# Attention over two heads at a time, with value products and denominators in column tiles of the array

## The chip, the cores and the metric

The kernel runs as one program on the 8 cores of one Trainium2 chip. The metric is the device time in microseconds (us) of the slowest core. Engines are called as in the profile: PE is TensorE (matmul; PEld its weight loads), DVE VectorE, ACT ScalarE, POOL GpSimd, SP the engine that issues most DMAs.

## What is computed

One inference step of a layer with attention and a linear recurrence side by side. The prompt has 4 sequences of 8192 tokens, width 1024; two cores share one, each with 8 blocks of 512 query tokens, and each core also decodes 4 short sequences of 16 tokens against a cache of 2048. The part that matters:

```
q: 8 heads x (64 + 32 rotary);  k: per head 64 from the latent + 32 rotary, shared by the heads;  v: 8 heads x 64
s = (q . k) * 96**-0.5, masked by chunks of 64 tokens: a key counts if its chunk is not later than the query's
o = softmax(s) @ v
x = x + concat(o, o_rg) @ w_out          # o_rg: the RG-LRU group
x = x + (gelu(conv(up_a)) * conv(up_b)) @ w_ffn_down     # ConvFFN, width 2816
```

The softmax is computed without a maximum: exp of the scores, the value products, the sum of the exps (the denominator), and a division at the end.

## The kernel before

Each engine's instructions are written as several threads, generators that yield a priority after each item: for PE they are X (transposes of the input), K (keys, values, decode attention), Q (queries), R (recurrence), S (scores, `A_qk_mm`), V (values, `A_av_mm`), F (output projection and ConvFFN). `plan` simulates the threads with a cost for each instruction (`Stand`) and fixes one static order for each engine: among the items that are ready it takes the one of lowest priority. The same planner hands out the 8 PSUM banks of 512 columns through `banks.take`: a matmul item names its options (`ONE`: one of banks 4 to 7; `TWO`: the pair 0, 1 or the pair 2, 3) and gets the one that has been free longest; the instructions that free it become waits.

Attention runs in 8 stages k, one for each block of 512 queries, against 8k+8 tiles of 128 keys; the FFN of stage k-1 and the projections of later blocks are interleaved by priority. For each head h and each two key tiles u (lines 1547 to 1626):
- S: two matmuls write scores, 128 keys by 512 queries each, into a pair of banks (lines 1556, 1557). The weights are a key tile in `KX` (64 rows of the head's own part, 64 rows of the rotary part), the moving operand is `QT` of the head.
- ACT: one exp over both, 128x1024, into one of three `PT` buffers (line 1567). On the last four key tiles the width falls in steps of 128 and DVE zeroes the masked corner (line 1586).
- V: two matmuls (lines 1623, 1624) whose weights are a tile of `VS`, 128 keys by 128 columns: 64 columns of values and 64 columns of ones, so that half of the accumulator's partitions get the product and the other half the denominator. One bank accumulates over all key tiles of a head; the next head takes another bank and waits only for the head before the last.
- After a head: ACT copies the product rows into `OSB` (line 1578), DVE the denominator rows into `DEN` (line 1596); after two heads DVE takes the reciprocal (line 1601) and multiplies into `OT` (line 1606), from which F's output projection reads (line 1795).

SP loads the operands (lines 1527 to 1545) in chunks of 1024 keys of one head, three DMAs each: `KX` from kn_s and kr2_s, `VS` from vs_s. The K thread writes those scratch tensors: `VX` (128 keys, 8 heads, 64 values and 64 ones) is filled half by DVE (line 889) and half by ACT (line 745) and stored by SP (line 696). POOL sets the ones at the start (for the first block to a flag that is 0 on cores whose sequence begins with padding) and again after the first block.

Other matmuls that the prediction reads: the up-projection (line 1817), the recurrence's gate (line 1481), and in the decode part the scores of new keys, with 64 columns of weights (lines 1089 to 1091), and their value product, with 64 rows (line 1095). Lines 1877 and 1882 are DVE's convolution passes of the FFN, line 1396 a pass over 512 columns in SBUF.

Of the kernel before, what the change touches and what calls it, by code (L numbers as in the profile page):

```python
# [17 lines left out]
NH = 8  # L18
# [97 lines left out]
class Stand:  # L116
# [22 lines left out]
    def matmul(self, out, lhsT, rhs, start, stop):  # L139
        return self.op(max(0.06, nfree(rhs) / 2400.0 + 0.003), 0.17)  # L140
# [71 lines left out]
def plan(programs, banks):  # L212
# [50 lines left out]
    while True:  # L263
# [44 lines left out]
def build_program():  # L308
# [60 lines left out]
    vs_s = dscr("vs_s", [NH, 128, NTILE, 128])  # L369
# [36 lines left out]
    VX = [sb("VX%d" % i, [128, 8, 128], BF16) for i in range(2)]  # L406
# [16 lines left out]
    PT = [sb("PT%d" % i, [128, 1024], BF16) for i in range(3)]  # L423
    KX = [sb("KX%d" % i, [128, 1024], BF16) for i in range(3)]
    VS = [sb("VS%d" % i, [128, 8, 128], BF16) for i in range(3)]
# [22 lines left out]
    def sig(name, slots=0):  # L448
# [5 lines left out]
    TWO = [(0, 1), (2, 3)]  # L454

# [6 lines left out]
                                    (("kn", 3), ("kr", 3), ("vs", 3), ("wf", 5), ("xm", 2))]  # L462
# [23 lines left out]

    def vx_ones(i):
        return VX[i][:].rearrange("p (a b) d -> p a (b d)", b=2)[:, :, 64:192]

# [13 lines left out]
    def C_gp(q):  # L503
# [27 lines left out]
        for i in range(2):  # L531
            q.e.memset(vx_ones(i), 1.0)
            i_ = q.e.memset(VX[i][0:1, 0, 0:1], 0.0)
        i_.then_inc(*C_pool.mark("v1"))
        q.wait_ge(*C_pool.at("v1"))
        for i in range(2):
            i_ = q.e.tensor_scalar(out=vx_ones(i), in0=vx_ones(i), scalar1=FLAG, scalar2=1.0, op0=ALU.mult,
                                   op1=ALU.mult)
# [125 lines left out]
    def K_sp(q):  # L664
        for b in range(NBLK):
# [25 lines left out]
            for s in range(4):  # L691
                t = 4 * b + s
                if t == 4:
                    q.wait_ge(*K_pool.at("one"))
                q.wait_ge(*K_act.at("vx", t))
                q.e.dma_start(out=vs_s[:, :, t, :].rearrange("h p d -> p h d"),
                              in_=VX[t % 2][:]).then_inc(*W_vs.mark(t))
                yield at_p(b, 0.7 + 0.05 * s)
# [20 lines left out]
    def K_scalar(q):  # L719
        for b in range(NBLK + 1):  # L720
# [47 lines left out]
    def K_gp(q):  # L768
        q.wait_ge(*C_pool.at("v"))
        for b in range(NBLK + 1):  # L770
# [48 lines left out]
            if b == 0:  # L819
                q.wait_ge(*K_pe.at("ho", 0))  # L820
                q.wait_ge(*W_vs.at(2))
                q.wait_ge(*W_vs.at(3))
                q.e.memset(CKVB[:, :, 256:257], 1.0)
                for i in range(2):
                    i_ = q.e.memset(vx_ones(i), 1.0)
                i_.then_inc(*K_pool.mark("one"))
# [17 lines left out]
    def K_vec(q):  # L844
# [3 lines left out]
        for b in range(NBLK + 1):  # L848
# [32 lines left out]
            for s in range(4):  # L881
                t = 4 * b + s
                base = VX[t % 2][:].rearrange("p (a b) d -> p a (b d)", b=2)
                if t >= 2:
                    q.wait_ge(*W_vs.at(t - 2))
                else:
                    q.wait_ge(*C_pool.at("v"))
                q.wait_ge(*K_pe.at("v", t))
                q.e.tensor_copy(out=base[:, :, 0:64],
                                in_=PS[banks.of("v", t)].rearrange("p (a b d) -> p a b d", a=4, b=2)[:, :, 0, :]  # L890
                                ).then_inc(*K_dve.mark("vx", t))
# [72 lines left out]
    def K_mm(q):  # L964
        q.wait_ge(*L_win.at(7))
        for b in range(NBLK):
# [37 lines left out]
            for s in range(4):  # L1004
                t = 4 * b + s
                p = banks.take(q, ("v", t), o, [(K_act, ("vx", t))])
# [104 lines left out]
    def last_pair(k):  # L1111
        return 4 * k + 3

# [27 lines left out]
    def Q_vec(q):  # L1141
        for k, s, t in q_tiles():
# [13 lines left out]
            for h in range(8):  # L1156
                if k:
                    q.wait_ge(*A_qk.at("s", k - 1, h, last_pair(k - 1)))
# [5 lines left out]
    def Q_mm(q):  # L1164
        q.wait_ge(*L_wq.at(2))
        for k in range(NOWN):
# [19 lines left out]
            for h in range(8):  # L1186
                if k:
                    q.wait_ge(*A_qk.at("s", k - 1, h, last_pair(k - 1)))
# [327 lines left out]
    def a_prio(k, h, u):  # L1516
        return k + (h + u / (4.0 * k + 4.0)) / 8.0

    ACH = [(k, h, c) for k in range(NOWN) for h in range(8) for c in range(k + 1)]
    AI = {x: i for i, x in enumerate(ACH)}  # L1520
    APR = [(k, h, u) for k in range(NOWN) for h in range(8) for u in range(4 * k + 4)]

    def a_parts(k, u):
        j = 2 * u - (8 * k + 4)
        return [(512 - 128 * max(0, j + x), 128 * max(0, j + x)) for x in range(2)]

    def A_sp(q):
        for i, (k, h, c) in enumerate(ACH):
            p = h // 2
            if i >= 3:  # L1530
                k3, h3, c3 = ACH[i - 3]
                q.wait_ge(*A_qk.at("s", k3, h3, 4 * c3 + 3))
            q.wait_ge(*W_kn.at(8 * c + p))
            q.wait_ge(*W_kn.at(8 * c + 4 + p))
            q.e.dma_start(out=KX[i % 3][0:64, :], in_=kn_s[h * 64:(h + 1) * 64, c * 1024:(c + 1) * 1024]
                          ).then_inc(*L_kn.mark(i))
            q.wait_ge(*W_krs.at(2 * c + 1))
            q.e.dma_start(out=KX[i % 3][64:128, :], in_=kr2_s[:, c * 1024:(c + 1) * 1024]).then_inc(*L_kr.mark(i))
            yield a_prio(k, h, 4 * c - 4)
            if i >= 3:  # L1540
                q.wait_ge(*A_av.at("v", k3, h3, 4 * c3 + 3))
            q.wait_ge(*W_vs.at(8 * c + 6))
            q.wait_ge(*W_vs.at(8 * c + 7))
            q.e.dma_start(out=VS[i % 3][:], in_=vs_s[h, :, c * 8:c * 8 + 8, :]).then_inc(*L_vs.mark(i))
            yield a_prio(k, h, 4 * c - 4)

    def A_qk_mm(q):
        for k, h, u in APR:
            i = AI[k, h, u // 4]
            (n0, l0), (n1, l1) = a_parts(k, u)  # L1550
            q.wait_ge(*L_kn.at(i))
            q.wait_ge(*L_kr.at(i))
            q.wait_ge(*Q_dve.at("qt", k, h))
            p = banks.take(q, ("s", k, h, u), TWO, [(A_act, ("p", k, h, u))])
            tt = 2 * u % 8
            q.e.matmul(PSP[p][:, 0:n0], KX[i % 3][:, tt * 128:(tt + 1) * 128], QT[:, h, l0:512], start=True, stop=True)  # L1556
            q.e.matmul(PSP[p][:, n0:n0 + n1], KX[i % 3][:, (tt + 1) * 128:(tt + 2) * 128], QT[:, h, l1:512],  # L1557
                       start=True, stop=True).then_inc(*A_qk.mark("s", k, h, u))
            yield a_prio(k, h, u)

    def A_scalar(q):
        for m, (k, h, u) in enumerate(APR):
            (n0, l0), (n1, l1) = a_parts(k, u)
            if m >= 3:
                q.wait_ge(*A_av.at("v", *APR[m - 3]))
            q.wait_ge(*A_qk.at("s", k, h, u))
            q.e.activation(out=PT[m % 3][:, 0:n0 + n1], in_=PSP[banks.of("s", k, h, u)][:, 0:n0 + n1], func=AF.Exp,  # L1567
                           scale=SCALE).then_inc(*A_act.mark("p", k, h, u))
            yield a_prio(k, h, u)

    def Ae_scalar(q):
        for k in range(NOWN):
            for h in range(8):
                r = slice(64 * (h % 2), 64 * (h % 2) + 64)
                if 8 * k + h >= 2:
                    q.wait_ge(*A_dve.at("ot", (8 * k + h - 2) // 8, (8 * k + h - 2) % 8 // 2))
                q.wait_ge(*A_av.at("v", k, h, last_pair(k)))
                q.e.copy(out=OSB[r, :], in_=PS[banks.of("acc", k, h)][r, :]).then_inc(*A_act.mark("o", k, h))
                yield a_prio(k, h + 1, 0)

    def A_vec(q):
        for m, (k, h, u) in enumerate(APR):
            (n0, l0), (n1, l1) = a_parts(k, u)
            if u >= 4 * k + 2:
                q.wait_ge(*A_act.at("p", k, h, u))
                q.e.memset(PT[m % 3][64:128, 0:2 * n0].rearrange("p (a n) -> p a n", a=2)[:, :, 0:64],
                           0.0).then_inc(*A_dve.mark("m", k, h, u))
                yield a_prio(k, h, u)

    def Ae_vec(q):  # L1590
        for k in range(NOWN):
            for h in range(8):
                r = slice(64 * (h % 2), 64 * (h % 2) + 64)
                z = slice(64 - 64 * (h % 2), 128 - 64 * (h % 2))
                q.wait_ge(*A_act.at("o", k, h))
                q.e.tensor_scalar(out=DEN[r, :], in0=PS[banks.of("acc", k, h)][z, :], scalar1=1e-30, scalar2=None,
                                  op0=ALU.add).then_inc(*A_dve.mark("den", k, h))
                yield a_prio(k, h + 1, 0)
                if h % 2:
                    q.wait_ge(*A_dve.at("den", k, h))  # L1600
# [914 lines left out]
```

## Time and profile before

| | |
|---|---|
| median of 3 runs | 3232.34 us (3227.34 to 3242.29) |
| the profiled execution | 3231.79 us |
| its span, slowest core (core 4) | 3230.8 us (cores 3202.2 to 3230.8) |
| PE busy | 2678.7 us, 83% of the span, 13540 matmuls recorded |
| ACT, DVE, POOL busy | 2165.7, 1973.4, 710.9 us |
| HBM read and written | 546.69 and 86.59 MB |

The span runs from the first to the last instruction of a core. A matmul's recorded duration includes its latency (a 512-column matmul lasts 0.38 us by itself while the next one starts after 0.22), so spacing is read from starts; a few per cent of the matmuls have no record, while weight loads all have one. In a timeline, neighbouring instructions of one line are merged into one row with their count (x8).

### The profile page before, as it was taken

The page shows a single profiled execution, that of the slowest core. Times are in us where ns is not written, and L with a number is a line of the kernel's source. Part 1 is how long each engine was busy: PE and PEld are TensorE (multiplying, and loading weights), DVE is VectorE, ACT ScalarE, POOL GpSimd, SP SyncE. Part 2 cuts the span into 40 slices and gives each one's busy share as a digit, 9 for nine tenths or more (in the row PEclk, how much of TensorE's full clock was granted, in tenths as well). Part 3 has the DMA queues.
Part 4 walks back from the last instruction along what each step waited for, and adds up shares of the span by engine and source line. Part 5 has one row for each costly group of instructions (what it writes and reads, how often), then busy time and mean ns, then how long its engine had stood idle before and what let it go on. Part 6 is the DMA issues. An engine that isn't in the chain of part 4 may idle for free.

```text
span 3230.8 us, 54187 instructions; the slowest of 8 cores (3202.2 to 3230.8 us)
## 1 busy us (share of the span) xinstructions
PE 2678.7 (83%) x13540; PEld 1243.5 (38%) x13804; DVE 1973.4 (61%) x3203; ACT 2165.7 (67%) x3204; POOL 710.9 (22%) x1366
## 2 busy tenths in 40 slices
PE   3454768888989899898999999999998899995665
PEld 2222333344434344344444444444443354442332
DVE  3465769766975686557753776457654265513892
ACT  2354557658666877687867987698876788861441
POOL 5323232312311232112311221022210122100231
PEclk7777889999999999999999999999999999997898
DMA  9978684578557855776567745785566766675456
GB/s 167 151 139 154 145 190 122 152 221 235 164 158 207 235 164 157 215 212 186 157 192 226 231 153 168 224 231 165 149 177 188 217 164 156 179 209 179 146 164 213
DMA packets 379242, 586.48 MB, mean 182 GB/s; under 512 B 118288, under 2 KB 143696, under 8 KB 378240
## 3 DMA queue, kind: packets, MB, share of 16 engines
q1 hardware_dynamic: 361232, 554.06, 59.4%
q0 software_dynamic: 17712, 28.94, 7.1%
q8 instruction: 127, 2.08, 0.3%
q14 instruction: 171, 1.40, 0.2%
HBM read 546.69 MB, written 86.59 MB: 196 GB/s over the span
## 4 chain that ended last, share of the span: by engine, by line
PE 56%; DMA 11%; issue 10%; ACT 10%; DVE 8%; SPq 2%; POOL 2%; DVEq 0%; ACTq 0%; POOLq 0%; another core or an unknown queue 0%
PE PSA L1817 13%; PE PSA L1836 8%; PE PSA L1623 6%; PE PSA L1624 6%; PE PSA L1556 5%; PE PSA L1557 5%; ACT PT L1567 4%; PE PSA L1471 2%; PE PSA L1795 2%; DMA WF<-wout_s 2%; DMA XT<-xp 2%; DMA WF<-wdn_s 2%; DMA kn_s<-KP 2%; PE PSA L973 1%; PE PSA L1496 1%
## 5 line engine op out<-in xcount | busy, mean ns | idle before, releaser
L1567 ACT ACTIVATE PT<-PSA 128x1024 bf16<-128x1024 f32 (+2 forms) x1152 | 1103.0, 990 | 312.7 <-PE PSA L1557 274.0
L1817 PE MATMUL PSA<-XN2T,WF 128*128 128x512 bf16 x2760 | 673.4, 387 | 53.8 <-ACT RA L2129 25.7
L1623 PE MATMUL PSA<-PT,VS 128*128 128x512 bf16 (+1 forms) x1083 | 409.6, 379 | 91.7 <-ACT PT L1567 67.2
L1556 PE MATMUL PSA<-QT,KX 128*128 128x512 bf16 (+1 forms) x1119 | 421.2, 378 | 50.1 <-ACT PT L1567 46.6
L1624 PE MATMUL PSA<-PT,VS 128*128 128x512 bf16 (+2 forms) x1144 | 425.7, 373 | 10.2 <-ACT PT L1567 5.0
L1557 PE MATMUL PSA<-QT,KX 128*128 128x512 bf16 (+2 forms) x1139 | 423.2, 372 | 6.3 <-ACT PT L1567 3.9
L1817 PEld LDWEIGHTS PSA<-XN2T,WF 128*128 128x128 bf16 x2816 | 274.2, 99 | 398.2 <-issue 102.7
L1905 POOL TENSOR_TENSOR ACB<-ACB,ACA 128x512 f32<-128x512 f32 x176 | 247.7, 1408 | 665.0 <-DVE ACB L1882 664.9
L1836 PE MATMUL PSA<-WF,HT 128*128 128x512 bf16 x1375 | 338.2, 382 | 36.7 <-DMA WF<-wdn_s 29.5
L1623 PEld LDWEIGHTS PSA<-PT,VS 128*128 128x128 bf16 x1152 | 113.1, 98 | 288.4 <-issue 204.2
L1836 PEld LDWEIGHTS PSA<-WF,HT 128*128 128x128 bf16 x1408 | 135.7, 98 | 203.9 <-issue 56.3
L1556 PEld LDWEIGHTS PSA<-QT,KX 128*128 128x128 bf16 x1152 | 113.1, 98 | 203.8 <-issue 91.8
L1861 ACT ACTIVATE ACB<-PSA,CST 128x512 f32<-128x512 f32 x176 | 136.7, 777 | 62.3 <-PE PSA L1817 58.7
L1861 ACT ACTIVATE ACA<-PSA,CST 128x512 f32<-128x512 f32 x176 | 136.9, 778 | 54.4 <-PE PSA L1817 44.6
L1877 DVE SCALAR_TENSOR_TENSOR ACA<-PSA,CST,ACA 128x511 f32<-128x511 f32 x176 | 130.8, 743 | 59.2 <-ACT ACA L1861 56.0
L1471 PE MATMUL PSA<-XNT,WR 128*128 128x512 bf16 x497 | 134.2, 410 | 36.2 <-DMA WR<-wrgx_s 25.6
L1557 PEld LDWEIGHTS PSA<-QT,KX 128*128 128x128 bf16 x1152 | 113.3, 98 | 115.3 <-issue 5.4
L1877 DVE SCALAR_TENSOR_TENSOR ACB<-PSA,CST,ACB 128x511 f32<-128x511 f32 x176 | 130.6, 742 | 44.1 <-ACT ACB L1861 41.2
L1381 DVE SCALAR_TENSOR_TENSOR XC<-RX,CST,XC 128x512 f32<-128x512 f32 (+1 forms) x204 | 151.8, 744 | 9.1
L1922 DVE SCALAR_TENSOR_TENSOR HT<-GF,ACB 128x512 bf16<-128x512 f32 x176 | 120.2, 683 | 48.2 <-POOL ACB L1905 26.4
L1624 PEld LDWEIGHTS PSA<-PT,VS 128*128 128x128 bf16 x1152 | 113.4, 98 | 87.5 <-issue 5.5
L1768 DVE TENSOR_TENSOR XM<-PSA,XM 128x512 f32<-128x512 f32 x64 | 41.6, 685 | 163.5 <-PE PSA L1836 163.3
(290 smaller groups left out, 4180.5 us busy)
## 6 DMA issues: line engine op xcount, KB each, us to landing
WF<-wup_s SPq DMA_DIRECT2D x352, 256.0 KB, 2.8
WF<-wdn_s SPq DMA_DIRECT2D x352, 256.0 KB, 4.2
VS<-vs_s SPq DMA_DIRECT2D x288, 256.0 KB, 4.2
KX<-kn_s SPq DMA_DIRECT2D x288, 128.0 KB, 3.7
KX<-kr_s SPq DMA_DIRECT2D x288, 128.0 KB, 3.9
XT<-xp SPq DMA_DIRECT2D x64, 512.0 KB, 7.0
WF<-wout_s SPq DMA_DIRECT2D x128, 256.0 KB, 6.7
WR<-wrgx_s SPq DMA_DIRECT2D x68, 256.0 KB, 5.0
```

The source lines that it names most:

```text
L1381: q.e.scalar_tensor_tensor(out=x, in0=r_x(c, b)[:, :, j:j + L], scalar=w[:, j:j + 1], in1=x, op0=ALU.mult, op1=ALU.add).then_inc(*R_dve.ma ...
L1471: i = q.e.matmul(PS[p][:, 0:N], WR[w % 3][:, k, :], xs[:, k, :], start=k == 0, stop=k == 7)
L1556: q.e.matmul(PSP[p][:, 0:n0], KX[i % 3][:, tt * 128:(tt + 1) * 128], QT[:, h, l0:512], start=True, stop=True)
L1557: q.e.matmul(PSP[p][:, n0:n0 + n1], KX[i % 3][:, (tt + 1) * 128:(tt + 2) * 128], QT[:, h, l1:512], start=True, stop=True).then_inc(*A_qk.m ...
L1567: q.e.activation(out=PT[m % 3][:, 0:n0 + n1], in_=PSP[banks.of("s", k, h, u)][:, 0:n0 + n1], func=AF.Exp, scale=SCALE).then_inc(*A_act.mar ...
L1623: q.e.matmul(PS[a][:, l0:512], VS[i % 3][:, tt, :], PT[m % 3][:, 0:n0], start=u == 0, stop=False)
L1624: q.e.matmul(PS[a][:, l1:512], VS[i % 3][:, tt + 1, :], PT[m % 3][:, n0:n0 + n1], start=False, stop=u == 4 * k + 3).then_inc(*A_av.mark("v ...
L1817: i = q.e.matmul(PS[p], WF[w % 5][:, c * 128:(c + 1) * 128], XN2T[:, c, :], start=c == 0, stop=c == 7)
L1836: i = q.e.matmul(PS[p], HT[:, 2 * c + x, tk], WF[w % 5][:, x * 512:(x + 1) * 512], start=c == 0 and x == 0, stop=c == 10 and x == 1)
L1861: i = q.e.activation(out=(ACB if isb else ACA)[j % 2][:], in_=PS[p], func=AF.Identity, scale=CST[:, C_FCW + ch * 3 + 2:C_FCW + ch * 3 + 3] ...
L1877: q.e.scalar_tensor_tensor(out=ac[:, 1:512], in0=PS[p][:, 0:511], scalar=CST[:, C_FCW + ch * 3 + 1:C_FCW + ch * 3 + 2], in1=ac[:, 1:512], ...
L1905: q.e.tensor_tensor(out=ACB[j % 2][:], in0=ACB[j % 2][:], in1=ACA[j % 2][:], op=ALU.mult).then_inc(*G_pool.mark("ab", k, j))
```

## The change

The attention works on two heads (a pair p) and one key tile t at a time, in place of one head and two key tiles. Chunks are 512 keys of two heads, in 4 buffers of `KX` and `VS`; `PT` has 4 buffers. Scores keep their shape, one matmul for each head. The ones are gone from `VX`, `vs_s` and `VS`. A value matmul has 64 columns of weights; the two of a tile write partitions 0 to 63 and 64 to 127 of one bank. The denominators come, for two key tiles and two heads, from four matmuls with 32 columns of ones each (`ON`; its first half holds the flag), placed at columns 0, 32, 64 and 96, in a second bank. After a pair ACT copies the whole product bank; DVE adds the two tiles' denominators, takes the reciprocal, spreads it over 128 partitions with three copies and multiplies. The accumulator and the denominators of a pair are started only when the ones of the pair before are read out. Banks 2 and 3 become single options (after 4 to 7) for all other matmuls, and a request takes the first free option of its list. The planner's cost of a matmul with fewer than 128 columns of weights is scaled with their number.

```diff
-    def matmul(self, out, lhsT, rhs, start, stop):
-        return self.op(max(0.06, nfree(rhs) / 2400.0 + 0.003), 0.17)
+    def matmul(self, out, lhsT, rhs, start, stop, tile_position=None):
+        return self.op(max(0.06, nfree(rhs) / 2400.0 + 0.003) * (nfree(lhsT) + 6.0 if nfree(lhsT) < 128 else 128) / 128.0,
+                       0.17)
...
-            o = min(x for x in fits if x[0] <= t + 1e-9)[1]
+            o = next(x for x in fits if x[0] <= t + 1e-9)[1]
...
-    VX = [sb("VX%d" % i, [128, 8, 128], BF16) for i in range(2)]
+    VX = [sb("VX%d" % i, [128, 512], BF16) for i in range(2)]
+    ON = sb("ON", [128, 2, 32], BF16)
...
+    ACC = ONE
+    ONE = ONE + [(2,), (3,)]
...
-            for s in range(4):
+            for s in (0, 2):
                 t = 4 * b + s
-                base = VX[t % 2][:].rearrange("p (a b) d -> p a (b d)", b=2)
-                q.wait_ge(*K_dve.at("vx", t))
-                q.e.copy(out=base[:, :, 192:256],
-                         in_=PS[banks.of("v", t)].rearrange("p (a b d) -> p a b d", a=4, b=2)[:, :, 1, :]
-                         ).then_inc(*K_act.mark("vx", t))
+                if t >= 2:
+                    q.wait_ge(*W_vs.at(t - 2))
+                q.wait_ge(*K_pe.at("v", t))
+                q.e.copy(out=VX[0][:], in_=PS[banks.of("v", t)]).then_inc(*K_act.mark("vx", t))
...
+    ACH = [(k, p, c) for k in range(NOWN) for p in range(4) for c in range(2 * k + 2)]
+    APR = [(k, p, t) for k in range(NOWN) for p in range(4) for t in range(a_tiles(k))]
...
     def A_sp(q):
+        for i, (k, p, c) in enumerate(ACH):
+            cs = slice(c * 512, (c + 1) * 512)
...
+            q.e.dma_start(out=KX[i % 4][0:64, :, :], in_=kn_s[p * 128:(p + 1) * 128, cs].rearrange(
+                "(a r) c -> r a c", a=2)).then_inc(*L_kn.mark(i))
+            q.wait_ge(*W_krs.at(c))
+            q.e.dma_start(out=KX[i % 4][64:128, :, :], in_=kr2_s[:, cs].unsqueeze(1).to_broadcast([64, 2, 512])
+                          ).then_inc(*L_kr.mark(i))
...
+            q.e.dma_start(out=VS[i % 4][:], in_=vs_s[p, :, c * 4:c * 4 + 4, :]).then_inc(*L_vs.mark(i))
...
     def A_qk_mm(q):
...
+            for a in range(2):
+                j = q.e.matmul(PSP[s][:, a * 512:a * 512 + 512 - lo], KX[i % 4][:, a, t % 4 * 128:t % 4 * 128 + 128],
+                               QT[:, 2 * p + a, lo:512], start=True, stop=True)
...
     def Ae_vec(q):
         for k in range(NOWN):
+            for p in range(4):
+                ps = PS[banks.of("den", k, p)]
...
+                q.e.tensor_scalar(out=DEN[0:64, :], in0=ps[0:64, :], scalar1=1e-30, scalar2=None,
+                                  op0=ALU.add).then_inc(*A_dve.mark("d1", k, p))
...
+                q.e.tensor_tensor(out=DEN[0:64, :], in0=ps[64:128, :], in1=DEN[0:64, :],
+                                  op=ALU.add).then_inc(*A_dve.mark("d2", k, p))
...
+                q.e.reciprocal(out=DEN[0:64, :], in_=DEN[0:64, :]).then_inc(*A_dve.mark("rc", k, p))
...
+                q.e.tensor_copy(out=DEN[64:96, :], in_=DEN[32:64, :])
+                q.e.tensor_copy(out=DEN[96:128, :], in_=DEN[32:64, :]).then_inc(*A_dve.mark("rb", k, p))
...
+                q.e.tensor_copy(out=DEN[32:64, :], in_=DEN[0:32, :]).then_inc(*A_dve.mark("ra", k, p))
...
+                q.e.tensor_tensor(out=OT[:, p, :], in0=OSB[:], in1=DEN[:],
+                                  op=ALU.mult).then_inc(*A_dve.mark("ot", k, p))
...
     def A_av_mm(q):
+        for m, (k, p, t) in enumerate(APR):
...
+            if t == 0:
+                if m:
+                    q.wait_ge(*A_act.at("o", *APR[m - 1][:2]))
+                    q.wait_ge(*A_dve.at("d2", *APR[m - 1][:2]))
+                c = banks.take(q, ("acc", k, p), ACC, [(A_act, ("o", k, p))])
+            for a in range(2):
+                q.e.matmul(PS[c][a * 64:(a + 1) * 64, lo:512], VS[i % 4][:, t % 4, a * 64:(a + 1) * 64],
+                           PT[m % 4][:, a, 0:512 - lo], start=t == 0, stop=t == last)
+            if t % 2 == 0:
+                yield a_prio(k, p, t)
+                continue
+            if t == 1:
+                yield a_prio(k, p, t)
+                z = banks.take(q, ("den", k, p), ACC, [(A_dve, ("d2", k, p))])
+            for x in range(2):
+                lx = a_low(k, t - 1 + x)
+                for a in range(2):
+                    r = 64 * x + 32 * a
+                    j = q.e.matmul(PS[z][r:r + 32, lx:512], ON[:, 0 if t < 4 else 1, :],
+                                   PT[(m - 1 + x) % 4][:, a, 0:512 - lx], start=t == 1, stop=t == last,
+                                   tile_position=(0, r))
...
+            j.then_inc(*A_av.mark("v", k, p, t))
+            yield a_prio(k, p, t)
```

## Rows read from the trace of the kernel before

**Rows 1.** Stretches: busy us (count) of PE, PEld, DVE, ACT, POOL; granted clock, DMA share, GB/s.
```profile
0.00:640.00 640.00, 386.99 (x1905) 180.25 (x1940) 397.90 (x623) 324.60 (x524) 207.76 (x430) 0.82 0.73 152
640.00:2400.00 1760.00, 1623.99 (x8038) 748.50 (x8198) 1155.90 (x1710) 1354.79 (x1894) 364.13 (x651) 0.99 0.66 193
...
2560.00:2900.00 340.00, 326.83 (x1840) 160.64 (x1876) 154.91 (x254) 273.11 (x336) 54.71 (x80) 1.00 0.69 183
```

**Rows 2.** TensorE (PE) in order of time, 2266 to 2270 us: start, duration, line, operation.
```profile
2266.64 0.38 PE L1623 MATMUL PSA<-PT,VS 128*128 128x512 bf16 x1
...
2267.07 0.38 PE L1623 MATMUL PSA<-PT,VS 128*128 128x512 bf16 x1
...
2268.37 1.89 PE L1817 MATMUL PSA<-XN2T,WF 128*128 128x512 bf16 x8
2270.10 0.38 PE L1623 MATMUL PSA<-PT,VS 128*128 128x512 bf16 x1
```

**Rows 3.** TensorE in order of time, 1602 us.
```profile
1601.96 0.38 PE L1481 MATMUL PSA<-XCB,W_RGA 128*128 128x512 bf16 x1
1602.17 0.38 PE L1623 MATMUL PSA<-PT,VS 128*128 128x512 bf16 x1
...
1602.61 0.38 PE L1556 MATMUL PSA<-QT,KX 128*128 128x512 bf16 x1
```

**Rows 4.** Groups of one shape: the value matmuls of line 1624.
```profile
L1624 PE MATMUL PSA<-PT,VS 128*128 128x512 bf16 x1016 | 390.8, 385 | 10.0 <-ACT PT L1567 5.0 <-DVE CQN L1144 0.9 <-issue 0.8
...
L1624 PE MATMUL PSA<-PT,VS 128*128 128x384 bf16 x64 | 21.3, 333 | 0.2
```

**Rows 5.** The value weight loads of line 1623: duration min/median/max, first and last start.
```profile
L1623 PEld LDWEIGHTS PSA<-PT,VS x1152: 95/98/152, 208.6 to 2923.6; 128*128 128x128 bf16 x192
```

**Rows 6.** TensorE in order of time around a score block of the decode part, 2628 us.
```profile
2627.92 0.27 PE L1081 MATMUL PSA<-CKVB,PTH 128*128 128x257 bf16 x1
2628.12 0.24 PE L1089 MATMUL PSA<-QTCD,VX 128*64 128x128 bf16 x1
...
2628.26 0.22 PE L1091 MATMUL PSA<-QTD,VX 128*64 128x128 bf16 x1
2628.41 0.39 PE L1556 MATMUL PSA<-QT,KX 128*128 128x512 bf16 x1
2628.64 0.38 PE L1557 MATMUL PSA<-QT,KX 128*128 128x512 bf16 x1
```

**Rows 7.** TensorE weight loads in order of time, 2628 us.
```profile
2628.12 0.11 PEld L1089 LDWEIGHTS PSA<-QTCD,VX 128*64 128x64 bf16 x1 [0.21 <-issue]
2628.15 0.11 PEld L1090 LDWEIGHTS PSA<-QTCD,VX 128*64 128x64 bf16 x1
```

**Rows 8.** TensorE in order of time around a matmul with 64 rows, 2630 us.
```profile
2629.50 0.38 PE L1817 MATMUL PSA<-XN2T,WF 128*128 128x512 bf16 x1
2629.81 0.28 PE L1095 MATMUL PSA<-VX,PTH 64*128 64x257 bf16 x1
2630.03 0.39 PE L1623 MATMUL PSA<-PT,VS 128*128 128x512 bf16 x1
```

**Rows 9.** Who TensorE waited for: total us, times, longest us.
```profile
PE PSA L1623 <- ACT PT L1567: 67.2, 96, 4.3
PE PSA L1556 <- ACT PT L1567: 46.6, 44, 12.0
...
PE PSA L1795 <- DMA WF<-wout_s: 33.7, 17, 11.4
```

**Rows 10.** Groups by line: busy us, mean ns | idle before, releasers.
```profile
L1567 ACT ACTIVATE PT<-PSA 128x1024 bf16<-128x1024 f32 (+2 forms) x1152 | 1103.0, 990 | 312.7 <-PE PSA L1557 274.0 <-PE PSA L1624 29.3 <-remote 4.4
...
L1596 DVE TENSOR_SCALAR DEN<-PSA 64x512 f32<-64x512 f32 x64 | 44.1, 688 | 38.3 <-ACT OSB L1578 37.0
...
L1578 ACT COPY OSB<-PSA 64x512 f32<-64x512 f32 x64 | 37.0, 578 | 15.8 <-PE PSA L1624 14.5 <-DVE OT L1606 0.6
...
L1396 DVE TENSOR_SCALAR RX<-RX 128x512 f32<-128x512 f32 (+1 forms) x68 | 27.2, 406 | 14.5 <-ACT RX L1290 14.4
```

More of the change, by code:

```diff
@@ L422, in build_program @@
     CATR = [sb("CATR%d" % i, [128, 4, 512], BF16) for i in range(2)]
[L423 to L425 removed]
+    PT = [sb("PT%d" % i, [128, 2, 512], BF16) for i in range(4)]
+    KX = [sb("KX%d" % i, [128, 2, 512], BF16) for i in range(4)]
+    VS = [sb("VS%d" % i, [128, 4, 128], BF16) for i in range(4)]
     OSB = sb("OSB", [128, 512], F32)
@@ L530, in C_gp @@
             q.e.tensor_copy(out=CKVB[:, j, 256:257], in_=FLAG)
[L531 to L534, printed above, removed]
+        q.e.memset(ON[:], 1.0).then_inc(*C_pool.mark("v1"))
         q.wait_ge(*C_pool.at("v1"))
-        for i in range(2):
-            i_ = q.e.tensor_scalar(out=vx_ones(i), in0=vx_ones(i), scalar1=FLAG, scalar2=1.0, op0=ALU.mult,
-                                   op1=ALU.mult)
+        i_ = q.e.tensor_scalar(out=ON[:, 0, :], in0=ON[:, 0, :], scalar1=FLAG, scalar2=1.0, op0=ALU.mult, op1=ALU.mult)
         i_.then_inc(*C_pool.mark("v"))
@@ L880, in K_vec @@
                     yield at_p(b, 0.55 + 0.03 * p)
-            for s in range(4):
+            for s in (1, 3):
                 t = 4 * b + s
-                base = VX[t % 2][:].rearrange("p (a b) d -> p a (b d)", b=2)
                 if t >= 2:
                     q.wait_ge(*W_vs.at(t - 2))
-                else:
-                    q.wait_ge(*C_pool.at("v"))
                 q.wait_ge(*K_pe.at("v", t))
-                q.e.tensor_copy(out=base[:, :, 0:64],
-                                in_=PS[banks.of("v", t)].rearrange("p (a b d) -> p a b d", a=4, b=2)[:, :, 0, :]
-                                ).then_inc(*K_dve.mark("vx", t))
+                q.e.tensor_copy(out=VX[1][:], in_=PS[banks.of("v", t)]).then_inc(*K_dve.mark("vx", t))
                 yield at_p(b, 0.7 + 0.05 * s)
@@ L1005, in K_mm @@
                 t = 4 * b + s
-                p = banks.take(q, ("v", t), o, [(K_act, ("vx", t))])
+                p = banks.take(q, ("v", t), o, [((K_dve if t % 2 else K_act), ("vx", t))])
                 for c in range(2):
@@ L1512, in R_mm, with a_tiles, a_prio, a_low @@
             yield 7.1
-    def a_prio(k, h, u):
-        return k + (h + u / (4.0 * k + 4.0)) / 8.0
-    ACH = [(k, h, c) for k in range(NOWN) for h in range(8) for c in range(k + 1)]
+    def a_tiles(k):
+        return 8 * k + 8
+    def a_prio(k, p, t):
+        return k + (p + t / (8.0 * k + 8.0)) / 4.0
+    def a_low(k, t):
+        return 128 * max(0, t - (8 * k + 4))
+    ACH = [(k, p, c) for k in range(NOWN) for p in range(4) for c in range(2 * k + 2)]
     AI = {x: i for i, x in enumerate(ACH)}
-    APR = [(k, h, u) for k in range(NOWN) for h in range(8) for u in range(4 * k + 4)]
@@ L1547, in A_qk_mm @@
     def A_qk_mm(q):
-        for k, h, u in APR:
-            i = AI[k, h, u // 4]
-            (n0, l0), (n1, l1) = a_parts(k, u)
+        for k, p, t in APR:
+            i = AI[k, p, t // 4]
+            lo = a_low(k, t)
             q.wait_ge(*L_kn.at(i))
             q.wait_ge(*L_kr.at(i))
[L1553 to L1559, printed above, removed]
@@ L1561, in A_scalar @@
-    def A_scalar(q):
[L1562 to L1569, printed above, removed]
+            q.wait_ge(*Q_dve.at("qt", k, 2 * p + 1))
@@ L1571, in Ae_scalar @@
     def Ae_scalar(q):
         for k in range(NOWN):
[L1573 to L1579, printed above, removed]
-    def A_vec(q):
[L1582 to L1588, printed above, removed]
+            for p in range(4):
+                if k or p:
+                    q.wait_ge(*A_dve.at("ot", k - (p == 0), (p - 1) % 4))
+                q.wait_ge(*A_av.at("v", k, p, a_tiles(k) - 1))
+                q.e.copy(out=OSB[:], in_=PS[banks.of("acc", k, p)]).then_inc(*A_act.mark("o", k, p))
+                yield a_prio(k, p + 1, 0)
@@ L1590, in Ae_vec @@
+    def A_vec(q):
+        for m, (k, p, t) in enumerate(APR):
+            if t >= 8 * k + 4:
+                q.wait_ge(*A_act.at("p", k, p, t))
+                q.e.memset(PT[m % 4][64:128, :, 0:64], 0.0).then_inc(*A_dve.mark("m", k, p, t))
+                yield a_prio(k, p, t)
     def Ae_vec(q):
         for k in range(NOWN):
[L1592 to L1600, printed above, removed]
-                    q.e.reciprocal(out=DEN[:], in_=DEN[:]).then_inc(*A_dve.mark("rc", k, h))
-                    yield a_prio(k, h + 1, 0)
-                    q.wait_ge(*A_dve.at("rc", k, h))
-                    if k:
-                        q.wait_ge(*F_pe.at("wf", WFI[k - 1, "o", 1, 1, h // 4]))
-                    q.e.tensor_tensor(out=OT[:, h // 2, :], in0=OSB[:], in1=DEN[:],
-                                      op=ALU.mult).then_inc(*A_dve.mark("ot", k, h // 2))
-                    yield a_prio(k, h + 1, 0)
```

113 lines of the change are left out of this document (57 added, 56 removed).

## The prediction

> **What bounds the kernel now.** I read the busy time by stretches first, then the order of the matmuls, then their spacing. TensorE is busy 92% of 640 to 2400 us and 96% of 2560 to 2900 us, at full granted clock; VectorE and ScalarE are at 66% and 77% of the first of these, and only the first 640 us leave TensorE loose, at 60% [rows 1]. "Busy" counts a matmul's latency, so the reader should look at starts: from 2266.64 to 2270.10 us sixteen matmuls of 512 columns start (four value, four score, eight up-projection), 0.216 us apart, and the seventeenth follows at once [rows 2]. That is a saturated engine: what the change adds to or takes from TensorE's stream there shows nearly whole in the time. The value blocks (two matmuls, 0.43 us) stand two by two in that stretch, at 2266.64 and 2267.07; elsewhere a block stands alone, here between a gate matmul at 1601.96 and the scores at 1602.61 [rows 3].
>
> **What the streaming of the value products is worth.** Of the 2304 value matmuls 2112 have 512 columns and 64 each have 384, 256 and 128 (the loop bounds; [rows 4] for the forms). At 0.216 us per 512 columns that is 456 + 21 = 477 us. Afterwards the same 2304 products use 64 of the 128 array columns each; if two run side by side they take 238 us. The denominators are 2304 more streams of the same widths; if four run side by side they take 119 us. The stream falls to 357 us, so 119 us are saved at best. Nothing in the trace shows two tiles of the array at work together. The nearest row is a pair of 64-column weight loads that begin 30 ns apart [rows 7]. A second tile can start that much later, and the delay counts because the block ends in a change of shape (below): 1152 times 30 ns is 35 us, and three more starts in each of 576 denominator groups, at half of that for half the columns (an estimate), 26 us. I take a saving of 119 - 61 = 58 us; ends: 119 (no stagger) and 33 (30 ns at all 2880 starts).
> The Trainium skill, TensorE: Matmul & The Clock Gate, "Measured speedup vs the span model", has tiles start only about 4 ns apart; by it the stagger would be an estimated 12 us, the saving 107, and the time about 3361. No run here shows it.
>
> **What the changes of shape cost.** This is the term that decides. The kernel has a few matmuls with 64 columns of weights, between full ones. A 257-column matmul starts at 2627.92, and the first 64-column one at 2628.12: 0.20 us, where 257 columns take 0.108. So 0.09 us pass in which nothing starts. The way back is the same: a 128-column stream (0.054) starts at 2628.26, the next full matmul at 2628.41, 0.15 later. The first full one then takes 0.23 instead of 0.216 [rows 6]. With half the rows in place of half the columns it is 0.31 against 0.216 going in and 0.22 against 0.108 coming out [rows 8]. Every change of the array's shape therefore costs 0.092 to 0.11 us; I take 0.095, and 0.01 more on each return.
> How many are there? Value weights are loaded from 208.6 to 2923.6 us, 1152 loads of the first of each block [rows 5]. Followed in order of weight loads, the 1152 blocks form 951 separate runs; 783 of the runs are one block alone. I keep that pattern, since exp releases the blocks one by one as before. Each run needs a change in and one out, 1902. Each of the 576 denominator groups needs one from 64 to 32 columns, and about 100 of them have another value block behind them in the same run and need one back. That is about 2580; 2580 x 0.095 + 951 x 0.01 = 255 us. Ends: if going between 64 and 32 columns is free, 1902 x 0.092 = 175; if every block stands alone (5 changes for two tiles), 2880 x 0.11 + 12 = 329. No row shows 64 to 32; I take the price of its nearest neighbour, 128 to 64.
> The Trainium skill, TensorEngine Tiling (Array Packing), "Key Properties", says that a change of mode, though not of tile, drains TensorE; by it the step from 64 to 32 would not be free and the 175 would drop out as an end.
>
> So TensorE's stream grows by 255 - 58 = 197 us (ends 175 - 119 = 56 and 329 - 33 = 296). The stages grow with k (32(k+1) blocks each), so nine tenths of it falls where TensorE is 92 to 96% busy, the rest where it is 60% busy; some is taken up by present waits of value matmuls for exp (67 us in all) and of score matmuls for their banks (47 us) [rows 9]. I take 0.85: **167 us** (48 to 252).
>
> **The other parts.** Scores: the same 2304 matmuls, and 1152 exps of the same width, 990 ns on average [rows 10]; nothing. The four PT buffers in place of three allow one more tile of lead; nothing taken.
> Hand-over between pairs: the accumulator of a pair can be started only after ScalarE has copied the last one and VectorE has made two passes over the denominators, 2 x 0.69 us [rows 10], 31 times. Queued behind that first value matmul are the next pair's value blocks, then exp when four PT are full, then the scores; TensorE's order puts up-projection or key groups of 0.9 us there, and those cover most of it. I take 6 us; ends 0 and 31 x (1.4 + one VectorE instruction ahead, 0.7) = 65 if no such group is there.
> VectorE: for each pair two passes over 512 columns as before (688 ns each), the reciprocal as before, and three copies of 32 partitions, at most 0.41 each by the nearest row [rows 10]: 32 x 1.2 = 39 us more on an engine at 66%. ScalarE makes 32 copies in place of 64 at 0.58 [rows 10]. Both lie beside TensorE; without that cover it would be 39 us. Each step waits for the one before on VectorE, and what is queued behind (conv and gate passes of the FFN) waits some tenths with it. Only the last pair's chain ends in the open, ahead of the last FFN: 2 us.
> Banks 2 and 3 for other matmuls: they get two more places, the scores lose their second pair of banks at times, accumulator and denominator hold two. I take 0; ends -30, and +47, a doubling of the scores' present bank wait.
> DMA: the 288 value loads halve in bytes, as do the stores behind VX; key loads keep their bytes in pieces of half the length. SP issues as many as before, and a fourth buffer keeps the lead. 0; end -10 for fewer late weight tiles (the longest such wait sums to 34 us [rows 9]). The casts into VX keep their columns and lose the wait of one engine for the other: 0. POOL loses three passes over the old ones columns and a wait at the start, where it also issues the weight casts: -5 (-8 to 0).
>
> **Sum.** 167 + 6 + 2 - 5 = 170 on the profiled execution's 3231.8 us, which stands 0.5 us under the median: **3402 us**. All ends together: 3234 and 3598.
>
> **Rivals.**
> Column tiles do not run together (so the change does not do what it says). Then the value products stay at 477, the denominators add 477, and with 255 for the changes 732 x 0.85 = 622: about 3857 us. Against it: the second 64-column load of [rows 7] starts while the matmul before it, which uses the same 128 rows, is still streaming, so weights are loaded beside a running matmul. For it: no row has two outputs in different column tiles. Chance 0.11.
> The Trainium skill, TensorE: Matmul & The Clock Gate, "What overlaps and what doesn't", lets a weight load overlap running matmuls only where the row groups differ, which here they do not; by that rule this rival is the one that holds, and [rows 7] differ from it.
> Faster: 64 and 32 columns count as one shape, and the blocks bunch. Denominators then follow a value block without a gap, and two changes are left for each run. With no stagger the point is 119 / 0.105 = about 1130 changes, 570 runs of two blocks. At four blocks a run there are 576 changes: 576 x 0.095 + 3 = 58 against 119 saved, 0.85 x 61 = 52, and with POOL's 5 about 3175 us. For it: pairs stand in [rows 2], and a shorter TensorE leaves more to wait for together. Against: 783 of 951 runs are single. Chance 0.06. With runs of two, the same mechanism ends near 3228, no change: chance 0.05.
> The hand-over and the banks: the pair's start is not covered and the scores lose a bank pair, 65 + 47 on top of the forecast less the 6: about 3510. For it: score matmuls already wait 47 us for exp to free a bank [rows 9], and in the last stage little else is left to fill in. Chance 0.14.
>
> **How the numbers follow.** The forecast has 0.64. It and the hand-over case, with the ends of the switch cost, give a range of 3270 to 3510; tiles one after the other (0.11) and part of the bunching case lie outside. What a measurement of this kernel can tell from no change is about 0.5%, 16 us: faster 0.06, same 0.05, slower 0.89.
>
> **What would show it.** In the changed profile: the second value matmul of a tile starting some 30 ns behind the first, and the four denominator matmuls likewise; about 0.095 us without a start at every change between full, 64 and 32 columns; a stretch such as [rows 2] taking longer for the same work; VectorE and ScalarE still below TensorE. Starts 0.216 us apart within a value block would show tiles in turn. No gap at the changes, or runs of four and more blocks, would make this wrong on the fast side; long waits of value matmuls for the denominators' passes, on the slow side.

## The result and the profile after

The changed kernel takes 3384 us (median of 5 runs); it stands at 1.0466 times the kernel before, 95% interval 1.0434 to 1.0498, some 150 us slower. In some executions the cores of one die run at a lower granted clock; the ratios in this text leave those out, and of the wide zero matmul below one run, 3239.82 us, was undisturbed (the cores of the undisturbed die in three others took 3222 to 3249 us).

The page of the changed kernel, core 5:

```profile
span 3382.3 us, 59039 instructions; the slowest of 8 cores (3348.3 to 3382.3 us)
PE 2871.7 (85%) x16108; PEld 1158.7 (34%) x16108; DVE 2023.3 (60%) x3267; ACT 2166.0 (64%) x3140; POOL 713.3 (21%) x1360
```

The stretches (busy us and count of PE, PEld, DVE, ACT, POOL, then granted clock, DMA share, GB/s), which answer to [rows 1]:

```profile
640.00:2400.00 1760.00, 1658.11 (x9233) 655.50 (x9232) 1147.74 (x1684) 1284.85 (x1760) 349.65 (x625) 0.98 0.58 168
...
2560.00:2900.00 340.00, 312.63 (x1946) 123.02 (x1945) 153.59 (x277) 243.35 (x310) 51.38 (x93) 0.95 0.55 140
```

TensorE is still the engine that is nearly always busy (94% and 92%), at a granted clock of 0.95 to 0.98 of full speed; VectorE and ScalarE stay well below (45% to 73%). The order of its work, in a stretch made up like [rows 2]:

```profile
2302.23 0.38 PE L1825 MATMUL PSA<-XN2T,WF 128*128 128x512 bf16 x1
2302.54 0.41 PE L1616 MATMUL PSA<-PT,VS 128*64 128x512 bf16 x2
2302.88 0.40 PE L1628 MATMUL PSA<-PT,ON 128*32 128x512 bf16 x4
2303.21 0.41 PE L1616 MATMUL PSA<-PT,VS 128*64 128x512 bf16 x2
2303.55 1.04 PE L1538 MATMUL PSA<-QT,KX 128*128 128x512 bf16 x4
2304.42 1.89 PE L1825 MATMUL PSA<-XN2T,WF 128*128 128x512 bf16 x8
2306.24 0.41 PE L1616 MATMUL PSA<-PT,VS 128*64 128x512 bf16 x2
```

Read the starts. The last up-projection matmul starts at 2302.23 and the first value matmul at 2302.54: 0.31 us, of which 0.216 are the stream. From the value pair to the four denominator matmuls it is 0.34, from those to the next value pair 0.33, from there to the scores 0.34. So the tile pair has four changes of shape, with gaps of about 0.09, 0.12, 0.11 and 0.12 us. The same work (two key tiles of two heads, four scores, eight up-projections) repeats after 3.70 us (2302.54 to 2306.24); before it was 3.46 [rows 2].

The two value matmuls of a row lasting 0.41 us together, and four denominators lasting 0.40, are the tiles at work side by side: one alone lasts 0.41 and 0.40 on average.

```profile
L1616 PE MATMUL PSA<-PT,VS 128*64 128x512 bf16 x2112 | 430.4, 407 | 118.6 <-ACT PT L1549 111.6 <-DVE DEN L1581 2.8 <-DVE PT L1567 1.7
...
L1628 PE MATMUL PSA<-PT,ON 128*32 128x512 bf16 x2112 | 221.5, 397 | 3.4 <-DVE CQNT L1129 1.8 <-DVE CKV L845 1.6
```

Groups of one shape: 2112 value matmuls of 407 ns are busy for 430 us, so two at a time; 2112 denominators of 397 ns for 222 us, so four at a time. Their weight loads:

```profile
2302.54 0.11 PEld L1616 LDWEIGHTS PSA<-PT,VS 128*64 128x64 bf16 x2 [0.42 <-issue]
2302.87 0.10 PEld L1628 LDWEIGHTS PSA<-PT,ON 128*32 128x32 bf16 x4 [0.23 <-issue]
```

Two loads of 64 columns together take the 0.11 us of one, four of 32 columns 0.10. Neither the starts nor the loads of the tiles are 30 ns apart, as the forecast took from [rows 7]. The view merges them into one row; in the trace's records the starts lie 3 ns apart (median), the loads 3 to 4.

The waits that [rows 9] showed:

```profile
PE PSA L1616 <- ACT PT L1549: 111.6, 145, 3.9
...
PE PSA L1538 <- ACT PT L1549: 37.7, 34, 4.9
...
PE PSA L1825 <- DVE ACA L1890: 8.7, 11, 2.7
...
PE PSA L1825 <- DVE ACB L1890: 5.3, 7, 3.1
...
PE PSA L1616 <- DVE DEN L1581: 2.8, 4, 1.1
```

Value matmuls wait 112 us for exp in place of 67, scores 38 in place of 47; the other rows are read further down. The end of a pair, which answers to [rows 10]:

```profile
L1581 DVE TENSOR_TENSOR DEN<-PSA,DEN 64x512 f32<-64x512 f32 x32 | 22.2, 693 | 1.5
L1577 DVE TENSOR_SCALAR DEN<-PSA 64x512 f32<-64x512 f32 x32 | 21.7, 678 | 14.5 <-PE PSA L1628 14.5
...
L1560 ACT COPY OSB<-PSA 128x512 f32<-128x512 f32 x32 | 18.7, 583 | 13.4 <-PE PSA L1628 13.3
...
L1589 DVE COPY DEN<-DEN 32x512 f32<-32x512 f32 x32 | 13.6, 424 | 0.4
```

Two passes at 0.68 and 0.69, a ScalarE copy at 0.58, and three copies of 0.42 us each: close to the forecast, which had at most 0.41 for a copy. Value matmuls wait 2.8 us in all for the second pass, a matmul of the recurrence once 10.9.

In the order of the two programs, the changed kernel has 2719 changes of shape, the kernel before 20.

### The profile page after: what moved, and what is told of

Its sections match the earlier page's. It is cut to its first block, busy times and chain, and to the rows that moved or that the text cites. A ratio compares the mean times of both kernels' runs of the same rounds, so it can differ in the third digit from the quotient of the medians.

```text
span 3382.3 us, 59039 instructions; the slowest of 8 cores (3348.3 to 3382.3 us)
## 1 busy us (share of the span) xinstructions
PE 2871.7 (85%) x16108; PEld 1158.7 (34%) x16108; DVE 2023.3 (60%) x3267; ACT 2166.0 (64%) x3140; POOL 713.3 (21%) x1360
## 4 chain that ended last, share of the span: by engine, by line
PE 66%; ACT 8%; DMA 8%; issue 7%; DVE 7%; POOL 2%; SPq 1%; DVEq 0%; ACTq 0%; POOLq 0%
PE PSA L1538 14%; PE PSA L1825 14%; PE PSA L1616 10%; PE PSA L1844 8%; PE PSA L1628 5%; ACT PT L1549 5%; PE PSA L1803 3%; PE PSA L1451 3%; DMA kn_s<-KP 2%; DMA XT<-xp 2%; PE PSA L956 1%; DMA vs_s<-VX 1%; DMA WF<-wout_s 1%; PE PSA L1476 1%; DVE RA L2240 1%
## 5 line engine op out<-in xcount | busy, mean ns | idle before, releaser
L1549 ACT ACTIVATE PT<-PSA 128x1024 bf16<-128x1024 f32 (+3 forms) x1152 | 1113.8, 988 | 527.9 <-PE PSA L1538 503.3
L1825 PE MATMUL PSA<-XN2T,WF 128*128 128x512 bf16 x2816 | 687.0, 387 | 38.7 <-ACT RA L2137 22.7
L1538 PE MATMUL PSA<-QT,KX 128*128 128x512 bf16 (+2 forms) x2304 | 674.1, 382 | 40.4 <-ACT PT L1549 37.7
L1616 PE MATMUL PSA<-PT,VS 128*64 128x512 bf16 (+2 forms) x2304 | 458.4, 399 | 119.9 <-ACT PT L1549 111.6
L1616 PEld LDWEIGHTS PSA<-PT,VS 128*64 128x64 bf16 x2304 | 130.1, 107 | 544.7 <-issue 537.6
L1538 PEld LDWEIGHTS PSA<-QT,KX 128*128 128x128 bf16 x2304 | 152.3, 98 | 302.6 <-issue 252.2
L1628 PE MATMUL PSA<-PT,ON 128*32 128x512 bf16 (+2 forms) x2304 | 230.8, 388 | 3.4 <-DVE CQNT L1129 1.8
L1921 DVE SCALAR_TENSOR_TENSOR GF<-GF,ACA 128x512 f32<-128x512 f32 x176 | 139.3, 792 | 35.5 <-ACT GF L1900 34.7
L1890 DVE SCALAR_TENSOR_TENSOR ACA<-PSA,CST,ACA 128x510 f32<-128x510 f32 x176 | 130.8, 743 | 7.5 <-issue 0.2
L1890 DVE SCALAR_TENSOR_TENSOR ACB<-PSA,CST,ACB 128x510 f32<-128x510 f32 x176 | 130.9, 744 | 4.7
```

The costliest lines, as they stand in the source:

```text
L1538: j = q.e.matmul(PSP[s][:, a * 512:a * 512 + 512 - lo], KX[i % 4][:, a, t % 4 * 128:t % 4 * 128 + 128], QT[:, 2 * p + a, lo:512], start=Tr ...
L1549: q.e.activation(out=PT[m % 4][:, :, 0:n], in_=PSP[banks.of("s", k, p, t)].rearrange("p (a n) -> p a n", a=2)[:, :, 0:n], func=AF.Exp, sca ...
L1616: q.e.matmul(PS[c][a * 64:(a + 1) * 64, lo:512], VS[i % 4][:, t % 4, a * 64:(a + 1) * 64], PT[m % 4][:, a, 0:512 - lo], start=t == 0, stop ...
L1628: j = q.e.matmul(PS[z][r:r + 32, lx:512], ON[:, 0 if t < 4 else 1, :], PT[(m - 1 + x) % 4][:, a, 0:512 - lx], start=t == 1, stop=t == last ...
L1825: i = q.e.matmul(PS[p], WF[w % 5][:, c * 128:(c + 1) * 128], XN2T[:, c, :], start=c == 0, stop=c == 7)
L1890: q.e.scalar_tensor_tensor(out=ac[:, 2:512], in0=PS[p][:, 0:510], scalar=CST[:, C_FCW + ch * 3:C_FCW + ch * 3 + 1], in1=ac[:, 2:512], op0= ...
```

## The experiments

| kernel | changes of shape | ratio to before, 95% interval |
|---|---|---|
| changed kernel | 2719 | 1.0466 (1.0434 to 1.0498) |
| pair structure, full-width values | 20 | 1.0140 (1.0116 to 1.0164) |
| two tiles to a block | 1741 | 1.0400 (1.0344 to 1.0457) |
| four tiles to a block | 899 | 1.0200 (1.0159 to 1.0240) |
| buffers of fours, blocks as in the change | 2680 | 1.0423 (1.0392 to 1.0453) |
| changed kernel, own score banks | 2585 | 1.0812 (1.0783 to 1.0841) |
| kernel before, shared banks | 20 | 0.9914 (0.9888 to 0.9940) |
| the same, one bank less | 20 | 1.0087 (1.0067 to 1.0107) |
| the same, all score banks shared | 20 | 1.0019 (0.9985 to 1.0054) |
| pair structure, full width, no hand-over wait | 20 | 1.0077 (1.0050 to 1.0104) |
| changed kernel, no hand-over wait | 2745 | 1.0445 (1.0408 to 1.0482) |
| kernel before, narrow zero matmul | 2324 | 1.0576 (1.0552 to 1.0600) |
| kernel before, wide zero matmul | 20 | 3239.82 us, one run |

The theory was that the changes of shape make the loss. The rival was that the rest does: the pair structure with its hand-over, its two accumulators and the shared banks. Below, one per cent is taken as 32.3 us.

**The price of a change by itself.** In the kernel before, between the two value matmuls of every block:

```diff
+            q.wait_ge(*C_pool.at("kv0"))
+            q.e.matmul(PS[a][0:64, l1:l1 + 16], ZERO[:], PT[m % 3][:, n0:n0 + 16], start=False, stop=False)
             q.e.matmul(PS[a][:, l1:512], VS[i % 3][:, tt + 1, :], PT[m % 3][:, n0:n0 + n1], start=False,
...
```

> The kernel before, with one matmul more between the two value matmuls of each block: 64 columns of zero weights, 16 moving columns, added into the accumulator. Nothing is saved, nothing else of the change is there; 2324 changes of shape in place of 20. At 0.094 us in and about 0.11 out, 2304 x 0.1 = 235 us on TensorE; shown by 0.85, as the forecast had it, 200 us, by the half or so that the column tiles showed, 130 us: 3375 to 3450 us. If the gaps at the changes of shape are not what costs, the same as its control.

and its control, 96 columns of zeros (`PS[a][0:96, ...]`):

> Control for the narrow zero matmul: the same with 96 columns of zero weights, which the trace of before shows (80 columns in the decode part) to run without a gap; same order of the program. 1152 short matmuls, some 0.03 to 0.06 us each: 35 to 70 us on TensorE, 3245 to 3290 us.

TensorE in order of time, narrow:

```profile
2270.60 0.38 PE L1625 MATMUL PSA<-PT,VS 128*128 128x512 bf16 x1
2270.91 0.20 PE L1627 MATMUL PSA<-PT,ZERO 128*64 128x16 bf16 x1
2271.04 0.39 PE L1628 MATMUL PSA<-PT,VS 128*128 128x512 bf16 x1
2271.27 0.38 PE L1558 MATMUL PSA<-QT,KX 128*128 128x512 bf16 x1
```

From the value matmul to the zero matmul 0.31 us (0.216 are stream, 0.09 gap), 0.13 back for 16 columns that stream for 0.007, and 0.23 for the first full one. And wide, core 4:

```profile
2269.96 0.38 PE L1625 MATMUL PSA<-PT,VS 128*128 128x512 bf16 x1
2270.18 0.17 PE L1627 MATMUL PSA<-PT,ZERO 128*96 128x16 bf16 x1
2270.20 0.38 PE L1628 MATMUL PSA<-PT,VS 128*128 128x512 bf16 x1
```

0.22 in and 0.02 out (27 ns in the trace's records, 0.02 more than the 16 columns stream): no gap like the narrow one's. Both kernels have the same order. They differ by some 175 us (1.0576 is 3415 us on its own runs of before; the control's run is 3240). The gaps of a narrow block sum to 0.094 + 0.123 + 0.01, or 0.227 us; the control has 0.02 of that too, so the two differ by 0.207 in each of 1152 blocks, 238 us, of which 175, about three quarters, show. So changes of shape alone, without pair, banks or tiles, slow this kernel by more than the whole change did, and the share that shows is below the forecast's 0.85.

**The pair structure without column tiles.** The kernel before with the new loops, shared banks and hand-over, but values as they were:

```diff
+                j = q.e.matmul(PS[c[a]][:, lo:512], VS2[i % 3][:, a, t % 4, :], PT2[m % 3][:, a, 0:512 - lo],
+                               start=t == 0, stop=t == last)
```

> The changed kernel's pair structure (two heads and one key tile at a time, chunks of 512 keys, accumulators of a pair started only when the last pair's are read, banks 2 and 3 shared) with the old full-width value matmuls, 64 columns of values and 64 of ones, and the old key and value scratch; three buffers each. No column tiles, 20 changes of shape as before. Changes of shape: near the kernel before plus the hand-over, 3225 to 3250 us. Pair structure (hand-over, banks, smaller DMA pieces) as the cause: most of the loss stays, 3330 us or more.

It came out at 1.0140, 45 us: between the two. The difference to the changed kernel, 1.0466 - 1.0140, is about 105 us (some two thirds of the loss). I put it down to the column tiles, though this kernel also has three buffers where the changed one has four, and the planner's old cost of a matmul; no run separates these. The pair structure is not the 6 us of the forecast. Its waits:

```profile
PE PSA L1633 <- ACT PT L1572: 136.1, 160, 3.8
PE PSA L1561 <- ACT PT L1572: 34.6, 34, 5.5
```

Value matmuls wait 136 us for exp; before it was 67 [rows 9].

**Its hand-over.** Taken out of this kernel, so that a pair's first value matmul waits for a bank alone:

```diff
-            if t == 0 and m:
-                q.wait_ge(*A_act.at("o", *APR[m - 1][:2]))
-                q.wait_ge(*A_dve.at("den", *APR[m - 1][:2]))
```

> The pair structure with full-width value matmuls (the first experiment), and the explicit wait of a pair's first value matmuls for the reading of the last pair's accumulators left out; the new pair takes other banks of 4 to 7, or waits for one. If the 48 us of the pair structure are the hand-over, 3230 to 3245 us; if they are something else (three PT buffers with two heads in each, the scores losing banks, smaller chunks), 3265 to 3285 us.

1.0077: 20 of the 45 us go, so the result lies between the two expectations and neither cause is the whole. The same wait, on `o` and `d2`, taken from the changed kernel:

> The changed kernel without the explicit wait of a pair's first value matmuls for the reading of the last pair's two banks. 2745 changes of shape. If the hand-over costs what a cover that is gone would make it, 31 x 2.1 = 65 us, about 3320 us; if it is covered, as the 6 us of the forecast, 3370 to 3390 us.

1.0445 against 1.0466, with intervals that overlap: no gain that can be told there. That TensorE's own gaps cover the wait in that kernel is argued, not shown.

**The shared banks.** First the changed kernel without them (`ONE = ONE + [(2,), (3,)]` left out):

> The changed kernel with banks 0 to 3 kept for the scores (other matmuls have 4 to 7 again, of which a pair holds two). 2585 changes of shape, 134 fewer. Changes of shape: 10 us less from them; beyond that, if the sharing of the score banks had cost time, faster than 3370 us; if it gave time, as I would now guess from the few waits of scores for banks, slower than 3384, up to 3500 us.

1.0812, 112 us slower than with them. Up-projection matmuls now wait 40 us for VectorE's convolution passes, which hold their banks (14 us in the changed kernel), and scores wait 51 us for exp, no less than with sharing:

```profile
PE PSA L1537 <- ACT PT L1548: 51.4, 68, 5.3
...
PE PSA L1824 <- DVE ACA L1889: 24.7, 20, 3.4
...
PE PSA L1824 <- DVE ACB L1889: 14.8, 11, 4.8
```

Then the kernel before with them and the rule of the first free option, and nothing else:

```diff
+    ACC = ONE
+    ONE = ONE + [(2,), (3,)]
...
-            o = min(x for x in fits if x[0] <= t + 1e-9)[1]
+            o = next(x for x in fits if x[0] <= t + 1e-9)[1]
...
```

> The kernel before with one part of the change alone: banks 2 and 3 are single options for the other matmuls, and a request takes the first free option of its list. One head at a time, full-width value matmuls. If sharing gives as much as it gave the changed kernel (its own score banks cost 110 us there), 3120 us; one accumulator holds less than a pair's two, so I expect part of that, 3160 to 3215 us. If banks bind only because a pair holds two of the four, 3225 to 3240 us; if the scores starve, slower.

0.9914, 28 us faster than the kernel before, and the fastest of all kernels here (3200 to 3207 us). Sharing all four score banks gives it back:

> The kernel before with all score banks shared, 0 and 1 too, as last options. If banks still bind the other matmuls, 3180 to 3200 us; if the scores then wait for a free pair, 3210 us or more.

1.0019, no different from the kernel before. And with shared banks but bank 7 withheld (`ONE = [(4,), (5,), (6,)]`):

> The kernel before with shared score banks, and bank 7 withheld from everything but the first two key blocks, the first query block, the last FFN stage and the decode part: as many banks as the pair structure, whose two accumulators hold two of 4 to 7 all the time, leaves to the others. If that is why the pair structure with full-width values is 50 us behind the kernel with shared banks, 3240 to 3265 us; if it is its loads or its order, 3200 to 3215 us.

1.0087: one bank is worth 56 us. The pair structure without its hand-over wait stands at 1.0077, 53 us behind the kernel with shared banks; the second accumulator bank explains it in size. The traces agree only in part: without the hand-over wait values wait 137 us for exp and scores 22, with a bank less it is 112 and 52. The waits of the kernel with shared banks, and of the one with a bank less:

```profile
PE PSA L1625 <- ACT PT L1569: 93.9, 122, 4.4
...
PE PSA L1558 <- ACT PT L1569: 33.5, 34, 5.2
```

```profile
PE PSA L1625 <- ACT PT L1569: 112.1, 151, 3.7
PE PSA L1558 <- ACT PT L1569: 52.1, 44, 5.0
...
PE PSA L1625 <- DVE DEN L1598: 11.5, 4, 7.4
```

Values and scores each wait some 18 us longer for exp, and values 12 us for a bank whose denominators VectorE has still to read.

**Fewer changes of shape with the tiles kept.** Value matmuls of two or four key tiles, then their denominators, in one block:

```diff
+        for m0 in range(0, len(APR), GRP):
...
+            for t in ts:
+                i, lo = AI[k, p, t // 4], a_low(k, t)
+                for a in range(2):
+                    q.e.matmul(PS[c][a * 64:(a + 1) * 64, lo:512], VS[i % NVS][:, t % 4, a * 64:(a + 1) * 64],
...
+            for t in ts[1::2]:
```

> The changed kernel with the value matmuls of two key tiles and their denominators issued in one block. Same matmuls, but 1741 changes of shape in the order of the program in place of 2719. Changes of shape, at about 0.108 us each and eight tenths shown: 978 x 0.108 x 0.8 = 85 us faster than the changed kernel, about 3300 us. Pair structure: no gain, or slower because the first tile's value product waits for the second exp: 3375 to 3400 us.

> As before with four key tiles to a block: four tiles of value matmuls, then both denominator groups; six PT buffers, three of KX and VS, OSB in bf16 to make room. 899 changes of shape. Changes of shape: 1820 x 0.108 x 0.8 = 157 us less than the changed kernel, about 3225 us, which is level with the kernel before. Pair structure: 3375 us or more, since the value products now wait for four exps.

> Control for the experiment with four tiles to a block: its six PT buffers, three of KX and VS and OSB in bf16, but value matmuls and denominators issued as in the changed kernel, 2680 changes of shape. Changes of shape as the reason that fours were faster: like the changed kernel, 3365 to 3390 us. Buffers as the reason: about 3300 us.

Two tiles gave 1.0400, about 3358 us where 3300 were expected (the interval reaches the changed kernel's); four gave 1.0200, about 3295 for 3225. The control has the buffers of fours and the blocks of the change, and stands at 1.0423; so the 72 us between it and fours belong to the blocks. The direction is the theory's, the size is not: 1781 changes at 0.108 us are 192 us of gaps, and 72 show. The waits, control first:

```profile
PE PSA L1618 <- ACT PT L1551: 97.8, 133, 3.5
PE PSA L1540 <- ACT PT L1551: 53.0, 40, 13.0
```

```profile
PE PSA L1540 <- ACT PT L1551: 145.3, 188, 6.3
PE PSA L1621 <- ACT PT L1551: 47.5, 80, 3.1
```

Scores wait 145 us for exp to free a bank in place of 53, values 48 in place of 98. Holding the values back for four tiles turns part of the gaps that were saved into waits for exp. Summed over the trace, the time from a matmul's start to the next, beyond its stream and the gap of its change of shape (pieces over 0.04 us, on the cores whose records are complete), comes to 620 to 637 us in the control and 725 to 753 with fours: nearly all of the 120 us that do not show went into waits, some 62 of them for exp. The others are spread over many causes.

## Why the prediction was right, step by step

The mechanism was right: TensorE's stream grows, because the changes of shape cost more than the tiles save. That the time came so near (3402 forecast, 3384 measured) is luck in part, as two misses offset each other: the stream grew by the forecast's amount but less of it showed, and the pair structure cost more.

- The stream. The saving of 119 us at best, less the stagger: starts are 3 ns apart, 2880 x 0.003 = 9 us, so 110 in place of 58. The Trainium skill, TensorE: Matmul & The Clock Gate, "Measured speedup vs the span model", has about 4 ns, and this trace agrees. Part of the 30 ns may be seen elsewhere: leaving a block of two tiles costs 0.12, while a single 64-column tile was left after 0.096 [rows 6] and, with the narrow zero matmul, after 0.10 beyond what its control takes. That this is the second tile's delay fits, but is not shown.
- The count. 2719 in place of 2580; blocks do stay mostly alone.
- The price. In order of the program, 1034 changes out of full width at 0.094, 1097 out of 64 columns at 0.12, 576 out of 32 columns at 0.11 and 1035 returns with 0.01 more are 97 + 132 + 63 + 10 = 302 us, where the forecast had 255. Between 64 and 32 columns it is not free: 0.12. The Trainium skill, TensorEngine Tiling (Array Packing), "Key Properties", says that a change of mode drains TensorE; the trace agrees in so far as each change leaves a gap.
- The net: 302 - 110 = 192 us, where the forecast had 197. The step's two halves were each off by about 50 in the same direction; that the difference held is luck.
- The share. The forecast's 0.85 is the term that was mis-sized: of 192 us 105 show in the step from full-width pairs to column tiles, 0.55, and 0.73 with the zero matmul in the kernel before. The forecast counted on the 114 us of [rows 9] alone to take some of it up. Summed as for the fours above, TensorE waits 706 to 726 us in the full-width pairs and 617 to 651 in the changed kernel; of the some 90 us less only 35 are waits for exp. Nor does the net show whole wherever TensorE is nearly always busy: by attention stages (from one stage's first exp to the next's, median of the cores) stages 5 and 6 of 0 to 7 grow by 61 us, where their blocks' part of the net is 69, but stages 2 to 4 and 7 by 37 of 107.
- Hand-over and banks. 6 and 0 were forecast, 45 us measured: 28 gained by sharing, 53 lost by the pair structure without its hand-over wait, which a bank less matches in size, and 20 to the hand-over in a kernel without gaps. The rival of hand-over and banks named the right place with too high a price for the changed kernel; "I take 0" for the banks was the step with the least support in it. The small terms (2 us at the end, 5 of POOL, nothing for DMA) no run separates.
- Rivals. That tiles run in turn is excluded by the spacing. The Trainium skill, TensorE: Matmul & The Clock Gate, "What overlaps and what doesn't", allows weight loads beside running matmuls only in other row groups; here two tiles with the same rows load and start together, so the measurement differs. That 64 and 32 columns are one shape is excluded by the 0.34 between them, and bunching in fours, tried by hand, still left a loss.

## What to carry to other kernels

Column tiles pay by the length of the block between changes of shape: set the gaps going in and out (here some 0.2 us for each visit, 0.3 with a second width; blocks of four tiles were still 2% slower than the kernel before) against the stream saved in that visit before writing any of it. Look in the trace for a matmul of the narrow shape that the kernel has already, however rare; five starts gave the price [rows 6]. A change that needs an accumulator bank more should be costed with a bank withheld: one of eight was worth 56 us here, and sharing two was worth as much as 112.

## What the runs showed of the hardware that was not expected

Two column tiles start 3 ns apart and their weights are loaded in the time of one load. Leaving a block of two or four tiles is dearer than entering it, 0.12 and 0.11 us against 0.094. Weights of 96 columns run without a gap, 64 columns with one, with 16 moving columns as with 512: sixteen cost some 0.2 us more for each visit than in the control.
